# Second mixer's gating projections in high and low operands

### Which function is being tuned?

```python
def odd_layer(h, positions, norm_g, w_in, qn_c, kn_c, w_out):
    hn = rms_norm(h, norm_g)
    proj = hn @ w_in                       # 1024 x 4096
    q, k, v, z = jnp.split(proj, [MIX_WIDTH, 2 * MIX_WIDTH, 3 * MIX_WIDTH], axis=-1)
    ...                                    # q, k normalised per head and rotated; attention gives o
    mixed = o.reshape(b, s_len, MIX_WIDTH) * jax.nn.silu(z)
    return h + mixed @ w_out
```

### What was edited?

The eight gate halves of the second mixer (24 to 31) join the list of halves whose weights are divided; the first mixer keeps its float32 halves. Normalised x is divided in two portions of four features each, in value halves 3 and 5: ScalarE copies, VectorE subtracts. TensorE waits for these parts in half 24. The division of the gate weights begins in half 22, two halves ahead, as it does for the output projection.

```diff
--- before.py
+++ after.py
@@ -45,6 +45,7 @@
 EARLY = 3
 FIRST_SPLITS, FIRST_AHEAD = 3, 2
 OUT_FIRST = 4
+HN_SPLIT_AT = 3, 5
 OUT_BEGUN = 2
 WARM, WARM_PARTED = 9, 5
 LAGS_LATE, JOIN_LATE = (0, 2, 4), 5
@@ -455,13 +456,13 @@
     return halves
 
 
-DIRECT = 32
+DIRECT = 32, 24
 
 
 def first_halves(order, layer):
 
     name, out = MIXERS[layer]["name"], MIXERS[layer]["out"]
-    halves = [Half(kind, order.index((name, 0, tile)), m, 0, KC, c) for kind, tile, m, c in mixer_halves(layer)[DIRECT:]]
+    halves = [Half(kind, order.index((name, 0, tile)), m, 0, KC, c) for kind, tile, m, c in mixer_halves(layer)[DIRECT[layer]:]]
     for kind, at in (("out", order.index((out, 0, 0))), ("gate", order.index(("w_gate", layer, 0)))):
         halves += [Half(kind, at + c // 2, c % 2, 0, KC, c) for c in range(KC)]
     return halves
@@ -1510,6 +1511,9 @@
 
                 def dense(h):
                     kind, tile, m, c = halves[h]
+                    if h >= DIRECT[layer]:
+                        split_products(layer, h - DIRECT[layer], ph1["x_hi"], ph1["x_lo"], h == DIRECT[layer] and wait_split)
+                        return
                     if m == 0:
                         taken["tile"] = take_tile()
                     w = taken["tile"]
@@ -1529,6 +1533,9 @@
                     mm.then_inc(full, 1)
                     if m == 1:
                         release_tile()
+
+                def wait_split(kc):
+                    pe.wait_ge(sem("hn_split"), kc + 1)
 
                 def forget():
                     bank, full = take_bank()
@@ -2427,8 +2434,12 @@
 
                 def dense(h):
                     kind, tile, m, c = halves[h]
-                    if h + FIRST_AHEAD >= DIRECT:
-                        first_weight(layer, h + FIRST_AHEAD - DIRECT)
+                    if h + FIRST_AHEAD >= DIRECT[layer]:
+                        first_weight(layer, h + FIRST_AHEAD - DIRECT[layer])
+                    if DIRECT[layer] < DIRECT[0] and h in HN_SPLIT_AT:
+                        for kc in range(4 * HN_SPLIT_AT.index(h), 4 * HN_SPLIT_AT.index(h) + 4):
+                            act.wait_ge(sem("normed"), tally.seen["normed"] - KC + kc + 1)
+                            nc.scalar.activation(ph1["x_hi"][:, kc, :], hn[:, kc, 0:SEQ], ACT.Copy).then_inc(sem("hn_hi_ready"), 1)
                     bank, free = full_bank()
                     evicted[h] = (turns.n - 1) % BANKS, (turns.n - 1) // BANKS
                     if kind == "v":
@@ -3229,8 +3240,13 @@
 
                 def dense(h):
                     kind, tile, m, c = halves[h]
-                    if h + FIRST_AHEAD >= DIRECT:
-                        split_low(halves_first[layer], h + FIRST_AHEAD - DIRECT, first_half)
+                    if h + FIRST_AHEAD >= DIRECT[layer]:
+                        split_low(halves_first[layer], h + FIRST_AHEAD - DIRECT[layer], first_half)
+                    if DIRECT[layer] < DIRECT[0] and h in HN_SPLIT_AT:
+                        for kc in range(4 * HN_SPLIT_AT.index(h), 4 * HN_SPLIT_AT.index(h) + 4):
+                            dve.wait_ge(sem("hn_hi_ready"), kc + 1)
+                            V.tensor_tensor(ph1["x_lo"][:, kc, :], hn[:, kc, 0:SEQ], ph1["x_hi"][:, kc, :].bitcast(F32),
+                                            ALU.subtract).then_inc(sem("hn_split"), 1)
                     evicted[h] = turns.next()
 
                 def products(h):
```

### What did one profiled run look like?

One profiled execution on the slowest core, in us unless ns is written; L12 is line 12 of the kernel. 1 busy time (PEld: TensorE's weight loads), 2 busy tenths in 40 slices (PEclk: granted clock), 3 DMA queues, 4 the chain that ended last, 5 costly groups with the idle time before them and its releaser, 6 DMA issues.

```text
span 2474.9 us, 43865 instructions
## 1 busy us (share of the span) xinstructions
PE 2332.1 (94%) x18452; PEld 1975.0 (80%) x18452; DVE 1496.0 (60%) x2463; ACT 963.0 (39%) x1640; POOL 76.4 (3%) x148
## 2 busy tenths in 40 slices
PE   8999999999999988877879999999999999999998
PEld 6788789788888766667767888888888887778997
DVE  5647477655577667766545655566654444575654
ACT  2344136523222566442324523223423222455542
POOL 0000000000000000000000000000000000000000
PEclk9999999999999999898989999999999999999999
DMA  8324535344456211000003344445343444213653
GB/s 307 111 85 171 200 107 185 111 139 153 145 184 207 105 52 35 1 4 21 4 3 136 128 145 137 152 171 171 128 152 131 151 153 165 76 35 126 219 187 134
DMA packets 55923, 311.04 MB, mean 126 GB/s; under 512 B 5936, under 2 KB 9392, under 8 KB 28080
## 3 DMA queue, kind: packets, MB, share of 16 engines
q1 hardware_dynamic: 32944, 224.75, 26.2%
q0 software_dynamic: 20736, 75.51, 9.2%
q10 hardware_dynamic: 2048, 7.98, 0.8%
HBM read 307.16 MB, written 1.05 MB: 125 GB/s over the span
## 4 chain that ended last, share of the span: by engine, by line
PE 82%; DVE 10%; ACT 4%; issue 3%; DVEq 0%; DMA 0%; SPq 0%; ACTq 0%
PE bank L1680 16%; PE bank L1683 16%; PE bank L1687 16%; PE bank L1525 7%; PE bank L1522 2%; PE bank L1775 2%; PE bank L1493 1%; PE bank L1500 1%; PE bank L1496 1%; PE bank L1310 1%; PE bank L1317 1%; PE bank L1313 1%; PE bank L1386 1%; PE bank L1621 1%; PE bank L1380 1%
## 5 line engine op out<-in xcount | busy, mean ns | idle before, releaser
L2858 DVE TENSOR_TENSOR w_lo<-ring,w_hi 128x1024 fp32r<-128x1024 f32 (+1 forms) x195 | 232.2, 1192 | 375.1 <-ACT w_hi L2262 375.1
L1680 PE MATMUL bank<-ffn_x_hi,w_hi 128*128 128x512 f32 x984 | 383.0, 389 | 0.0
L1683 PE MATMUL bank<-ffn_x_lo,w_hi 128*128 128x512 f32 x984 | 382.8, 389 | 0.0
L1687 PE MATMUL bank<-ffn_x_hi,w_lo 128*128 128x512 f32 x984 | 382.8, 389 | 0.0
L2262 ACT ACTIVATE w_hi<-ring 128x1024 fp32r<-128x1024 f32 (+1 forms) x195 | 200.2, 1028 | 261.3 <-PE bank L1683 230.3
L2762 DVE SCALAR_TENSOR_TENSOR ms<-mod_rows,c_silu 128x1024 f32<-128x1024 f32 x216 | 263.5, 1220 | 1.9
L1680 PEld LDWEIGHTS bank<-ffn_x_hi,w_hi 128*128 128x128 f32 x984 | 184.7, 188 | 38.8 <-DVE w_lo L2858 0.6
L1687 PEld LDWEIGHTS bank<-ffn_x_hi,w_lo 128*128 128x128 f32 x984 | 184.7, 188 | 38.6
L1683 PEld LDWEIGHTS bank<-ffn_x_lo,w_hi 128*128 128x128 f32 x984 | 184.7, 188 | 38.0
L1680 PE MATMUL bank<-ffn_h_hi,w_hi 128*128 128x512 f32 x484 | 189.1, 391 | 0.0
L1687 PE MATMUL bank<-ffn_h_hi,w_lo 128*128 128x512 f32 x484 | 188.3, 389 | 0.0
(11 more groups left out here) (544 smaller groups left out, 5162.8 us busy)
## 6 DMA issues: line engine op xcount, KB each, us to landing
ring<-in_stream SPq DMA_DIRECT2D x211, 1024.0 KB, 4.9
mod_rows<-in_mod_stream POOLq DMA_DIRECT2D x144, 512.0 KB, 3.9
one_const<-in_one ACTq DMA_DIRECT2D x1, 1665.0 KB, 15.0
mix_const<-in_two ACTq DMA_DIRECT2D x1, 1440.0 KB, 6.7
win_const<-in_win ACTq DMA_DIRECT2D x1, 1216.0 KB, 5.2
x<-in_x SPq DMA_DIRECT2D x4, 256.0 KB, 4.7
c_silu<-in_c SPq DMA_DIRECT2D x1, 1024.0 KB, 9.8
x<-in_x SPq DMA_DIRECT2D x1, 1024.0 KB, 25.0
```

The source lines that it names most:

```text
L1680: mm = pe.matmul(bank[:, 0:tok], w_high, hi, start=k == 0, stop=False)
L1683: mm = pe.matmul(bank[:, 0:tok], w_high, lo, start=False, stop=False)
L1687: mm = pe.matmul(bank[:, 0:tok], w_low, hi, start=False, stop=last)
L2858: V.tensor_tensor(low[:, 0:h.nk, :], raw_half(h), high[:, 0:h.nk, :].bitcast(F32), ALU.subtract).then_inc(sem("w_split"), 1)
```

### How long did it take before?

| | us |
|---|---|
| time, median of 3 runs | 2477.74 (2472.57 to 2481.58) |
| the profiled execution: time | 2476.65 |
| the profiled execution: span | 2474.9 |
| TensorE busy with matmuls | 2332.1 (94%) |
| VectorE busy | 1496.0 (60%) |
| ScalarE busy | 963.0 (39%) |
| mean granted TensorE clock, share of full speed | 0.974 |

### What was expected?

TensorE was taken to bound the kernel over the second mixer's gating halves; 4.8 us given back, 3 us of it lost again, a gain near 2 us. Predicted 2476 us, range 2469 to 2482 us.

### Faster or slower?

Change in run time: +0.39%.

The changed kernel takes 2485.57 us (median of 18 runs, 2480.20 to 2490.22) against 2474.86 us for the kernel before, measured again beside it (18 runs). The ratio is 1.0039, with a 95% interval of 1.0029 to 1.0049: slower by 10.7 us in the medians.

The account below looks back on a forecast made before the run.

Parts of the forecast that it names:

- The gain of the products, 8 x 0.60 = 4.8 us: Second mixer's eight gating halves: high and low operand matmuls give TensorE back 4.8 us, 0.19% of the run.
- The division of x in the value halves costs nothing: Value halves: the sixteen operations dividing x come where nobody waits for them.
- "Two subtractions take 2.46 us of" VectorE's 2.50 us of idle time per pair of halves: Where VectorE normalises and rotates heads: two weight subtractions take 2.46 us of its 2.50 us idle per pair.
- About a microsecond lost per pair, 3 us in all: VectorE falls about a microsecond behind per pair, partly becoming TensorE waiting; 3 us of the 4.8 us taken back overall.
- The last attention units' part: Last attention units: one more 1.06 us copy falls where ScalarE is nearly full, with table loads of 1.28 us.
- The named other side, in-order queues blocked ahead of the attention units with 2485 us: Last six halves: weight work blocks VectorE and ScalarE, TensorE stalls about 2 us each; slower by over 0.3%: 6%.

### Why was the prediction wrong?

The main cause: TensorE now waits for the division of the gate weights. The division lies in a loop that VectorE and ScalarE go through in turn, and its cost is more than the faster products give back. With the same products and no division the kernel took 2469.64 us against 2475.49 us before; with the division it took 2485.57 us against 2474.86 us, and between 336 and 403 us of the span TensorE stood still for 9.9 us, before the change for 0.33 us.

- **The gain of the products, 8 x 0.60 = 4.8 us: right.** Where the gate halves' products ran without the division, a half fell from 3.45 to 2.87 us in the chain, and the medians by 5.9 us (ratio 0.9973, 0.9960 to 0.9986). In the changed kernel a half behind an attention unit took 2.96 us from its first start to the next instruction's, before 3.46 us, which makes 4.0 us for eight.
- **The division of x in the value halves costs nothing: right.** The eight value halves and the first two of the heads take 40.3 us from first start to the next half (240.51 to 280.77), before 40.1 us.
- **"Two subtractions take 2.46 us of" VectorE's 2.50 us of idle time per pair of halves: the step that failed.** The idle time was counted as room. The subtraction did not run in it: it stands at the head of VectorE's queue for ScalarE's copy, the copy stands behind the exponentials of an attention unit, and these wait for VectorE's own maximum. So the idle time moved ahead of the subtraction (2.53, 2.32, 2.53 and 5.28 us of it), and copy and subtraction each lengthened the loop: with the order the same, cutting the subtraction to an eighth brought 2475.04 us, and cutting the copy to an eighth 2478.91 us. The Trainium skill, "TensorE: Matmul & The Clock Gate", section "Architectural detail: the array is 16× 32×32, not 1× 128×128", calls ScalarE and VectorE strict FIFO queues; these waits agree with it.
- **The order alone doesn't explain it either.** With the subtraction moved behind the attention unit, all work kept, VectorE's waits for the copies fell from 16.7 to 7.4 us, and the time only to 2480.55 us (ratio 1.0019). In that trace the chain runs through VectorE alone from 357.7 to 366.0 us, through rotation, head norm, part of an attention unit and then the subtraction, before TensorE begins half 28, the fifth gate half: the added work still lay ahead of TensorE's next weights. How much each engine's share weighs is less sure than that both count. In single profiled executions, the part of the run that the change touches grew by 10.5 us; cutting the subtraction took 8.2 us of that away, cutting the copy 3.5 us.
- **About a microsecond lost per pair, 3 us in all: too small.** TensorE's idle time rose by 9.6 us, with 4.46 us at once ahead of half 28. The last attention units' part was as foreseen in kind: 1.4 and 1.1 us of the 9.9 us, behind ScalarE's table loads and copies.
- **The clock was left out.** Behind the 4.46 us of idle time TensorE ran half 28 at 1.2 GHz (products 0.21 us apart in place of 0.12 us; granted clock 0.50 from 370.6 to 375.9 us, 1.00 before the change), which cost 2.3 us. The clock rose again, and fell a second time behind the waits of the last attention units; the last unit's products and the embedding product lost 1.6 us by that. Together this is 3.9 us, nearly all that the faster products had given back. The Trainium skill, the same page, section "What's actually happening", has the lower clock as the default that activity releases; the trace agrees, with both falls behind waits. How much of the loss the clock makes in other executions isn't measured.
- **The named other side, in-order queues blocked ahead of the attention units with 2485 us, is in part what happened.** Moving the subtraction out of the way returned 5.0 of the 10.7 us in the medians, and 3.1 of 10.5 us in the profiled executions. That 2485 us agrees with the measured 2485.57 us is partly luck: it was added up from 2477.7 us, while the kernel before took 2474.86 us beside the changed one, so the named loss was 7.2 us and the measured one 10.7 us; it had 12 us of stalls and no clock, where 9.6 us and 3.9 us were measured; and the stalls gathered ahead of half 28 and behind the last units instead of 2 us in each of six halves.

### What carries over to other kernels?

Idle time in an engine's queue is room only for work whose inputs are there when the idle time begins. Before filling it, follow the new work's releaser through its own queue: if that comes back to the engine with the idle time, the new pieces on both engines can lengthen the loop, however low their busy shares are. And where the fed engine is TensorE, look for the price of a wait in two places, as here: once as idle time (9.6 us) and once as the slower products behind it (3.9 us).

### What did the runs show of the hardware?

A float32 contraction of 256 columns took two instructions and 3.46 / 8 = 0.43 us, three products of high and low operands 3 x 0.12 = 0.36 us. So the division of the operands returned 0.5 to 0.6 us of 3.46 us per half on TensorE, for 1.06 us of ScalarE's and 1.23 us of VectorE's time.

The medians of equal work in another order differ by about 5 us, and single executions of one kernel spread over some 12 us (2472.83 to 2485.12 us with the subtraction moved). The granted clock between 357 and 371 us of the profiled executions was 0.82 with the change, 0.83 with the copy cut, 0.88 with the subtraction cut, 0.76 with the subtraction cut and moved, and 1.00 without the division. In each of the first four TensorE had waited 2.8 to 4.5 us ahead of half 28. At the last unit the clock fell a second time with the change, with the subtraction moved and with the copy cut, and stayed at 1.00 with the subtraction cut, in either place, though TensorE had idle time of the same order there (1.1 to 1.5 us at once with each): these rows don't tell what decides it.
